# Norm sums streamed along the products that feed them, and seven block products in place of eight for gate and up

**Trace summary.** The page is one execution under the profiler, slowest core; times in us unless marked ns, Lnnn a source line. Parts: engine busy times, 40 slices in busy tenths (PEclk is TensorE's granted clock), DMA queues, the critical chain, the costliest instruction groups (busy, mean ns, idle before and its releaser), DMA issues. The chain is left out here.

```text
span 5163.6 us, 46563 instructions
## 1 busy us (share of the span) xinstructions
PE 4767.3 (92%) x19101; PEld 2426.8 (47%) x19101; DVE 1380.7 (27%) x2610; ACT 1003.7 (19%) x1773; POOL 516.4 (10%) x525
## 2 busy tenths in 40 slices
PE   7999999899999999989999998789989986899997
PEld 3444444344444444434444444344578842344443
DVE  2000000244444444323212100343056724100001
ACT  1000000144444444110000000322222213000001
POOL 0000000032222222200000000100033300000000
PEclk9999999999999999999999999999989988999998
DMA  2111111111111110112222111022111102888886
GB/s 83 37 37 41 41 41 40 38 44 36 36 39 38 35 38 15 37 47 84 74 65 90 53 39 35 18 61 60 33 67 51 60 25 95 317 301 303 307 305 207
DMA packets 334626, 435.39 MB, mean 84 GB/s; under 512 B 61536, under 2 KB 262990, under 8 KB 334416
## 3 DMA queue, kind: packets, MB, share of 16 engines
q1 hardware_dynamic: 328352, 410.40, 24.0%
q0 software_dynamic: 4752, 17.30, 1.4%
q10 hardware_dynamic: 1312, 4.72, 0.2%
HBM read 394.62 MB, written 33.57 MB: 83 GB/s over the span
## 5 line engine op out<-in xcount | busy, mean ns | idle before, releaser
L730 PE MATMUL bank<-hT,ring 128*128 128x512 f32 x1536 | 688.7, 603 | 26.0 <-ACT mix_r L813 14.2
L325 PE MATMUL bank<-hT,ring 128*128 128x512 f32 x1408 | 612.5, 596 | 19.5 <-DVE hT L272 19.5
L349 PE MATMUL bank<-ffn_hidden,ring 128*128 128x512 f32 x1408 | 608.1, 595 | 12.9 <-DMA ring<-in_w_ffn_down 12.0
L334 PE MATMUL bank<-hT,ring 128*128 128x512 f32 x1408 | 607.9, 592 | 0.0
L730 PEld LDWEIGHTS bank<-hT,ring 128*128 128x128 f32 x1536 | 290.8, 193 | 386.8 <-issue 341.7
L325 PEld LDWEIGHTS bank<-hT,ring 128*128 128x128 f32 x1408 | 268.1, 191 | 354.9 <-issue 333.8
L349 PEld LDWEIGHTS bank<-ffn_hidden,ring 128*128 128x128 f32 x1408 | 268.3, 191 | 350.5 <-issue 336.5
L334 PEld LDWEIGHTS bank<-hT,ring 128*128 128x128 f32 x1408 | 267.5, 190 | 336.7 <-issue 336.7
L377 DVE TENSOR_TENSOR ffn_hidden<-bank,temp 128x512 f32<-128x512 f32 x88 | 60.9, 692 | 1067.8 <-PE bank L334 1067.8
L368 ACT ACTIVATE temp<-bank 128x512 f32<-128x512 f32 x88 | 52.5, 597 | 1162.7 <-DVE ffn_hidden L377 594.7
L2376 PE MATMUL bank<-more,hidT 128*128 128x512 f32 x512 | 224.0, 595 | 12.7 <-ACT hidT L2406 12.7
(11 more groups left out here) (387 smaller groups left out, 5192.3 us busy)
## 6 DMA issues: line engine op xcount, KB each, us to landing
ring<-in_w_gate SPq DMA_DIRECT2D x64, 1024.0 KB, 7.1
more<-in_w_up SPq DMA_DIRECT2D x64, 1024.0 KB, 5.4
more<-in_w_down SPq DMA_DIRECT2D x64, 1024.0 KB, 4.9
ring<-in_w_ffn_gu SPq DMA_DIRECT2D x44, 1024.0 KB, 5.1
ring<-in_w_in SPq DMA_DIRECT2D x76, 512.0 KB, 3.8
ring<-in_w_mod SPq DMA_DIRECT2D x24, 1024.0 KB, 5.2
ring<-in_w_ffn_down SPq DMA_DIRECT2D x16, 1024.0 KB, 5.1
ring<-in_w_out SPq DMA_DIRECT2D x8, 1024.0 KB, 5.2
```

The lines of the kernel that those rows point to most:

```text
L325: last = T.matmul(k.bank[n][:, :], tile[:, a, c * P:(c + 1) * P], k.hT[:, a, h * HALF:(h + 1) * HALF], start=a == 0, stop=a == KC - 1)
L334: last = T.matmul(k.bank[4 + n % 2][:, :], tile[:, a, c * P:(c + 1) * P], k.hT[:, a, h * HALF:(h + 1) * HALF], start=a == 0, stop=a == KC - 1)
L349: last = T.matmul(k.bank[n][:, :], tile[:, a, c * P:(c + 1) * P], hidden[:, c0 + a, h * HALF:(h + 1) * HALF], start=c0 + a == 0, stop=c0 + ...
L730: last = T.matmul(b[:, :], tile[:, a, :], k.hT[:, a, h * HALF:(h + 1) * HALF], start=a == 0, stop=a == KC - 1)
```

**Old kernel.**

| what | before |
|---|---|
| median of 3 runs | 5167.73 us (5165.71 to 5169.98) |
| the profiled execution, its time and its span | 5165.2 us, 5163.6 us |
| TensorE matmul busy | 4767.3 us (92%) |
| VectorE busy | 1380.7 us (27%) |
| ScalarE busy | 1003.7 us (19%) |
| mean granted TensorE clock | 0.968 |
| mean DMA rate | 84 GB/s |

**Reference program.**

```python
FFN_RES = 0.5   # D_MODEL = 1024, D_FF = 2816
def _rmsnorm(x, g):
    y = x * lax.rsqrt(jnp.mean(x * x, axis=-1, keepdims=True) + EPS)
    return y * g
def _swiglu(h, w_gu, w_down):
    g, u = jnp.split(h @ w_gu, 2, axis=-1)
    return (jax.nn.silu(g) * u) @ w_down
# first block
x = x + FFN_RES * _swiglu(_rmsnorm(x, norm_ffn1), w_ffn1_gu, w_ffn1_down)
h = _rmsnorm(x, norm_mix)
...                       # recurrence and window attention on h @ w_in
x = x + y @ w_out
x = x + FFN_RES * _swiglu(_rmsnorm(x, norm_ffn2), w_ffn2_gu, w_ffn2_down)
# second block
c_in = rms_norm(ctx, norm1_g) * (1 + csc1) + csh1     # 256 context tokens
a_in = rms_norm(x, norm1_g) * (1 + sc1) + sh1
...                       # chunked delta rule and a small MLP
x = x + gt1 * (mixed @ w_out_2)
f_in = rms_norm(x, norm2_g) * (1 + sc2) + sh2         # router and 16 experts on f_in
...
```

**Modification.** Three things change together.

- From the second pass on, gate and up are each made as a 2x2 block product (2 column blocks of weights, 2 halves of tokens, 2 halves of depth) with 7 products of 4 matmuls in place of 8. VectorE adds the weight blocks of each tile (4 operations, into ring slot 2 and in place), adds the token blocks once per feed-forward (into `xT`, whose contents are written to DRAM before and read back for the down passes), and combines the products (7 operations per tile). Silu reads SBUF now, and gate and up have three PSUM banks each.
- The squares of the norms named mix, ffn2, lat and route are taken as each tile of the preceding product is added, and their sums are matmuls inside that product. The first half of tokens is scaled beside the last outputs. The outputs go in the order of token halves, and the first outputs of a feed-forward wait for single scaled tiles.
- The context is turned and normed between the first products of the second block, several barriers are gone, and the modulation tiles use ring slot 3 alone.

```diff
+MADE_BY = {"mix": ("x_added", "ffn1"), "ffn2": ("out_added", "mix"), "lat": ("x_added", "ffn2"), "route": ("out_added", "mix2")}
+ADDED = [(h, j * WCOL // P + c) for j in range(D // WCOL) for c, h in PAIRS]
+FIRST_HALF = ADDED.index((0, KC - 1))
+def sums_of(k, name, h):
+    return k.bank[(4 if MADE_BY[name][0] == "x_added" else 6) + h]
+def stream_pe(k, name, at):
+    s, T = k.s, k.pe
+    h, c = ADDED[at]
+    T.wait_ge(*s.at("rms_squared", name, h, c))
+    T.matmul(sums_of(k, name, h)[:, :], k.ones[:, :], k.squares[at % 2][:, :], start=c == 0, stop=c == KC - 1
+             ).then_inc(*s.up("rms_summed", name, h, c))
+def stream_act(k, name, dst, shift=None):
+    s, A = k.s, k.act
+    for at, (h, c) in enumerate(ADDED):
+        A.wait_ge(*s.at(*MADE_BY[name], c * P // WCOL, PAIRS.index((c % (WCOL // P), h))))
+        if at >= 2:
+            A.wait_ge(*s.at("rms_summed", name, *ADDED[at - 2]))
+        A.activation(k.squares[at % 2][:, :], k.xT[:, c, h * HALF:(h + 1) * HALF], ACT.Square
+                     ).then_inc(*s.up("rms_squared", name, h, c))
+        if at == FIRST_HALF:
+            root_act(k, name, 0)
+            if shift is not None:
+                shift_act(k, name, dst, 0, shift)
...
+def beside_dve(k, name, gain, n):
+    if n == 1:
+        invert_dve(k, name, 0)
+        scale_dve(k, name, k.hT, gain, 0, range(0, KC // 2))
+    elif n == 2:
+        scale_dve(k, name, k.hT, gain, 0, range(KC // 2, KC))
+def second_half(k, name, gain, shift=None):
+    root_act(k, name, 1)
+    if shift is not None:
+        shift_act(k, name, k.hT, 1, shift)
+    invert_dve(k, name, 1)
+    scale_dve(k, name, k.hT, gain, 1, range(KC))
 -PAIRS = [(c, h) for c in range(WCOL // P) for h in range(NH)]
+PAIRS = [(c, h) for h in range(NH) for c in range(WCOL // P)]
...
+FIRST, BY_S2, BY_S1, BY_S3, BY_12, BY_22, BY_S4 = range(7)
+BANK_OF_PRODUCT = (0, 1, 2, 1, 0, 1, 2)
+HK = KC // 2
+def weight_block(k, g, c, kh):
+    return weight_tile(k, g)[:, kh * HK:(kh + 1) * HK, c * P:(c + 1) * P]
+def weight_sum(k, g, m):
+    return k.ring[2][:, (2 * g + m) * HALF:(2 * g + m + 1) * HALF].rearrange("q (k n) -> q k n", k=HK)
+def token_block(k, kh, h):
+    return k.hT[:, kh * HK:(kh + 1) * HK, h * HALF:(h + 1) * HALF]
+def token_sum(k, m):
+    return k.xT[:, 2 * m - 2:2 * m, :].rearrange("q a (b n) -> q (a b) n", n=HALF)
...
+            sp.dma_start(weight_tile(k, g), wide[:, :, i * WCOL + g * FF:i * WCOL + g * FF + WCOL]
                          ).then_inc(*s.landed(f"ring_in{g}", name, "up", i))
+        if i == 0:
+            sp.wait_ge(*s.at("rms_scaled", name, 1, KC - 1))
+            sp.dma_start(k.x_kept, k.xT[:, :, :]).then_inc(*s.landed("x_out", name))
...
+            sp.wait_ge(*s.at("x_out", name))
+            sp.dma_start(k.xT[:, :, :], k.x_kept).then_inc(*s.landed("x_back", name))
...
-            elif i or name == "ffn2":
-                sp.wait_ge(*(s.at("down_full", name, i - 1, 3) if i else s.at("mod_weighed", MOD_TILES - 4)))
+                sp.wait_ge(*(s.at("down_used", name, i - 1, g) if i else s.at(full_of(g), name, FFN_PASSES - 1, BY_S4)))
+            elif i:
+                sp.wait_ge(*s.at("down_full", name, i - 1, 3))
...
+    def in_seven(i, g):
+        banks = k.bank[3 * g:3 * g + 3]
+        sides = ((weight_block(k, g, 0, 0), token_block(k, 0, 0)), (weight_sum(k, g, 1), token_sum(k, 2)),
+                 (weight_sum(k, g, 0), token_sum(k, 1)), (weight_block(k, g, 1, 0), token_sum(k, 3)),
+                 (weight_block(k, g, 0, 1), token_block(k, 1, 0)), (weight_block(k, g, 1, 1), token_sum(k, 4)),
+                 (weight_sum(k, g, 1), token_block(k, 1, 1)))
+        T.wait_ge(*s.at(f"ring_in{g}", name, "up", i))
+        for m, (rows, tokens) in enumerate(sides):
+            if m == FIRST:
+                if i > 1:
+                    T.wait_ge(*s.at("c_11", name, i - 1, g))
+                else:
+                    T.wait_ge(*(s.at("hidden_made", name, 0, 3) if g else s.at("gated", name, 0, 3)))
+            elif m == BY_S2:
+                T.wait_ge(*s.at("tokens_added", name, 2))
+                T.wait_ge(*s.at("weights_added", name, i, g, 2))
+                if i > 1:
+                    T.wait_ge(*s.at("c_21", name, i - 1, g))
+            elif m == BY_S1:
+                T.wait_ge(*s.at("weights_added", name, i, g, 1))
+                if i > 1:
+                    T.wait_ge(*s.at("c_12", name, i - 1, g))
+            elif m == BY_S3:
+                T.wait_ge(*s.at("tokens_added", name, 4))
+                T.wait_ge(*s.at("weights_added", name, i, g, 3))
+                T.wait_ge(*s.at("u_made", name, i, g))
+            elif m == BY_12:
+                T.wait_ge(*s.at("first_kept", name, i, g))
+            elif m == BY_22:
+                T.wait_ge(*s.at("v_made", name, i, g))
+            elif m == BY_S4:
+                T.wait_ge(*s.at("weights_added", name, i, g, 4))
+                T.wait_ge(*s.at("u_more", name, i, g))
+            for a in range(HK):
+                last = T.matmul(banks[BANK_OF_PRODUCT[m]][:, :], rows[:, a, :], tokens[:, a, :],
+                                start=a == 0, stop=a == HK - 1)
+            last.then_inc(*s.up(full_of(g), name, i, m))
...
+                    if g == 2 and a == cn // 2 and 4 * i + n:
+                        stream_pe(k, then, 4 * i + n - 1)
...
+    def add_tokens():
+        V.wait_ge(*s.at("x_out", name))
+        for m, (to, x, y, op) in enumerate(((1, token_block(k, 0, 1), token_block(k, 0, 0), ALU.subtract),
+                                            (2, token_block(k, 1, 1), token_sum(k, 1), ALU.subtract),
+                                            (3, token_block(k, 1, 1), token_block(k, 0, 1), ALU.subtract),
+                                            (4, token_block(k, 1, 0), token_sum(k, 2), ALU.subtract))):
+            if m in (1, 3):
+                V.wait_ge(*s.at("tokens_added", name, 1 if m == 1 else 2))
+            V.tensor_tensor(token_sum(k, to), x, y, op).then_inc(*s.up("tokens_added", name, to))
+    def add_weights(i, g):
+        V.wait_ge(*s.at(f"ring_in{g}", name, "up", i))
+        if i > 1:
+            V.wait_ge(*s.at(full_of(g), name, i - 1, BY_S4))
+        V.tensor_tensor(weight_sum(k, g, 0), weight_block(k, g, 1, 0), weight_block(k, g, 1, 1), ALU.add
+                        ).then_inc(*s.up("weights_added", name, i, g, 1))
+        V.wait_ge(*s.at("weights_added", name, i, g, 1))
+        V.tensor_tensor(weight_sum(k, g, 1), weight_sum(k, g, 0), weight_block(k, g, 0, 0), ALU.subtract
+                        ).then_inc(*s.up("weights_added", name, i, g, 2))
+        V.tensor_tensor(weight_block(k, g, 1, 0), weight_block(k, g, 0, 0), weight_block(k, g, 1, 0), ALU.subtract
+                        ).then_inc(*s.up("weights_added", name, i, g, 3))
+    def last_weights(i, g):
+        V.wait_ge(*s.at(full_of(g), name, i, BY_S2))
+        V.wait_ge(*s.at("weights_added", name, i, g, 2))
+        V.tensor_tensor(weight_sum(k, g, 1), weight_block(k, g, 0, 1), weight_sum(k, g, 1), ALU.subtract
+                        ).then_inc(*s.up("weights_added", name, i, g, 4))
+    def both(i, g, to, event, full, x, b):
+        V.wait_ge(*s.at(full_of(g), name, i, full))
+        V.tensor_tensor(to, k.bank[3 * g + b][:, :], x, ALU.add).then_inc(*s.up(event, name, i, g))
+    def times(i, n, c, h, x):
+        V.tensor_tensor(hidden_part(k, i, c, h), hidden_part(k, i, c, h), x, ALU.mult).then_inc(*s.up("hidden_made", name, i, n))
+    for n, (c, h) in enumerate(PAIRS):
+        V.wait_ge(*s.at("gated", name, 0, n))
+        V.wait_ge(*s.at("up_full", name, 0, n))
+        V.tensor_tensor(hidden_part(k, 0, c, h), k.bank[4 + n % 2][:, :], k.temps[n % 2][:, :], ALU.mult
+                        ).then_inc(*s.up("hidden_made", name, 0, n))
+        if n == 0:
+            add_tokens()
+    add_weights(1, 0)
+    if name == "ffn2":
+        modulate_dve(k, 1)
+    for i in range(1, FFN_PASSES):
+        V.wait_ge(*s.at("first_kept", name, i, 0))
+        if i > 1:
+            V.wait_ge(*s.at("c_12", name, i - 1, 0))
+        both(i, 0, k.u[0], "u_made", BY_S2, k.first[0], 1)
+        last_weights(i, 0)
+        add_weights(i, 1)
+        V.wait_ge(*s.at("u_made", name, i, 0))
+        both(i, 0, hidden_part(k, i, 1, 0), "v_made", BY_S3, k.u[0], 1)
+        V.wait_ge(*s.at("v_made", name, i, 0))
+        both(i, 0, hidden_part(k, i, 1, 1), "c_22", BY_S1, hidden_part(k, i, 1, 0), 2)
+        both(i, 0, k.u[0], "u_more", BY_S1, k.u[0], 2)
+        both(i, 0, hidden_part(k, i, 0, 0), "c_11", BY_12, k.first[0], 0)
         if name == "ffn2":
-            for m in (2 * i, 2 * i + 1):
-                modulate_dve(k, m)
+            modulate_dve(k, 2 * i)
+        V.wait_ge(*s.at("c_22", name, i, 0))
+        both(i, 0, hidden_part(k, i, 1, 0), "c_21", BY_22, hidden_part(k, i, 1, 0), 1)
+        V.wait_ge(*s.at("u_more", name, i, 0))
```

(148 more changed lines are left out.)

237 lines of the change are left out of this document (154 added, 83 removed).

**Outcome.** Run time went down by 4.2%.

| | before | after |
|---|---|---|
| median | 5168.29 us, 4 runs (5165.71 to 5169.98) | 4951.18 us, 4 runs (4945.25 to 4954.03) |
| the profiled execution's span | 5163.6 us | 4952.8 us |
| mean granted TensorE clock | 0.968 | 0.973 |

The ratio is 0.9579, 95% interval 0.9562 to 0.9595: 217 us, or 4.2%, faster. The forecast was 4955 us.

What follows compares the result with a forecast made beforehand. TensorE was taken to bound the kernel in gate and up. Removed records 131, norms and context 67, ring slot 12 and clock 4 sum to 214 us, so 4954 us; predicted 4955 us, range 4920 to 5000 us.

Steps and rivals of the forecast that it cites:

- The largest term: Gate and up: seven products remove 320 TensorE records, 139 us, less 8 us, leaving 131 us.
- 8 us for delays: Gate and up: 8 us taken off for token sums, modulation that delays a weight sum, and the longer tail.
- The 0.435 us of the forecast: Gate and up: time of one TensorE matmul record, taken as 612.5/1408 us.
- ready about one product before TensorE wants it: Seven-product tiles: each VectorE combination has one product of slack, 3.5 us, before its bank or operand is wanted.
- The rival of the forecast: VectorE's in-order chain holds each of 40 tiles by 6 us, returning 240 us, near 5190 us; slower overall given 0.03.
- ffn1, wait for the second half hidden: Before the first gate and up: the norm stays, but half of tokens first hides its 9.8 us.
- norm mix: Norm ahead of the mix product: no shift between the halves, 11 us saved.
- norm ffn2: Norm ahead of the second feed-forward: no shift between the halves, 11 us saved.
- norm lat with the context: Norm ahead of qkv: streamed, with context work taken between products, saves 28 us of 47 us.
- norm route: Norm ahead of the router: same form as lat, but its result is wanted whole, 7 us saved.
- ring slot of the down product: Down product: its 12.0 us wait for the ring slot that modulation held goes.
- The last few us: Whole kernel: fewer gaps mean less time at the lower clock, a few us, counted as 4 us.

**Why the prediction was right.**

The kernel went from 5168.3 to 4951.2 us; 4955 us was forecast. The largest term came out near its size for the reason that was given. That the total came within 4 us is in part luck: among the terms of the norms, one was 13 us too high, another 10 us too low and a third 6 us too high, and these errors nearly cancelled.

**The main cause: 320 matmul records fewer, with VectorE's work hidden behind the others.** The forecast took 139 us for the records removed from gate and up and gave back 8 us for delays, 131 us. With eight products put back alone, the kernel took 5087.6 us, so the seven are worth 136.4 us; by the gate and up stages of the traces it is 136.2 us. A tile (four 128x512 outputs from one 1 MB tile of weights) went from 27.47 to 24.03 us on TensorE, 7/8, with no idle time in it. Two small sizes were off and partly cancelled: a record (half of one float32 matmul) costs 27.47/64 = 0.429 us, so 320 of them are 137 us and not 139. The 0.435 us of the forecast is the gate row's busy time by its count. That quotient is not free of overlap: it counts the last 0.16 us of each tile twice (tiles last 27.63 us and start every 27.47 us), and it holds slower records behind the row's waits (29.37 us for the first 64 of the second feed-forward). And the 8 us given back for delays were about 1. The Trainium skill, page "FP8 and Floating Point Precision", section "TensorE Precision Notes", says that a true float32 matmul makes four passes through the array. The trace agrees: a 128x512 matmul, two records, takes 0.858 us, and an estimate from these four passes, 4 x 512 columns at 2.4 GHz, is 0.853 us. One product of four matmuls lasts 3.43 us, as long as five VectorE operations on 128x512 of 0.69 us.

**VectorE had room, and the room was at the right place.** The forecast said that each combination (a VectorE addition that turns products into outputs) is ready about one product before TensorE wants it. In the trace the tightest one in a gate tile, which the sixth product waits for, had 3.6 us of idle time ahead of it and was ready 2.4 us early, 0.7 of a product. With 16 more additions put there in each tile of the first feed-forward, the kernel took 5018.4 us, and TensorE waited 3.34 us in gate tiles and 1.4 us in up tiles. So there was slack for about ten more additions in a gate tile, an estimate from (9.71 - 3.34)/0.61, and not for any number: that run's VectorE was busy 342 us of a stretch of 525 us and yet held TensorE. The rival of the forecast, a VectorE chain that holds each of the 40 tiles by 6 us, did not come about. The Trainium skill, page "VectorE: DVE Perf Modes", section "The TRN2 errata — SBUF-src ops pay a fixed extra latency per instruction", gives (N+151)/0.96 ns for a float32 tensor_tensor addition; for 512 that is 691 ns, and the trace agrees with 0.68 to 0.69 us each. In the run with 16 more additions, these start every 0.61 us when nothing holds them (16 in 9.71 us).

**The norms: the sum was near, its parts were not.** The forecast gave 67 us to the norms and the context work and 12 us to a wait of the down product for a ring slot that the modulation held. The norms are named after what follows them: ffn1, mix, ffn2, lat (the qkv product) and route (the router). The stages between first matmuls show, in us, against what was forecast:

| term | forecast | measured |
|---|---|---|
| ffn1, wait for the second half hidden | 9.8 | 3.5 |
| norm mix | 11 | -1.9 |
| norm ffn2 | 11 | 12.4 |
| norm lat with the context | 28 | 32.4 (56.1 less 12.0 for the slot and less the 11.7 by which the stage behind it, with the context work, grew) |
| norm route | 7 | 17.1 |
| ring slot of the down product | 12 | 12.0 |

The 32.4 us carry an uncertainty of some 7 us, since the stage behind took between 920.1 and 927.6 us with the same code.

The step that failed is mix. The forecast gave it 11 us, as ffn2, with the remark that neither has a shift between the halves. Streaming the sums can remove at most the 1.58 + 1.39 = 2.97 us of waits ahead of them; most of 11 us had to come from the 11.84 us behind them, and so from a product that begins on the first half of tokens. The product of mix waits for both, since the norm writes `hT` re-ordered by sides of the grid, so that every 512-column operand holds tokens of both halves. TensorE's timeline around the norm, before, where it stood alone (L254 sums, L730 product), and after (L293 sums, L517 down product, L1004 product):

```profile
972.10 7.49 PE L254 MATMUL bank<-squares,ones 128*128 128x512 f32 x16 [1.58 <-ACT squares L233]
980.98 7.53 PE L254 MATMUL bank<-squares,ones 128*128 128x512 f32 x16 [1.39 <-ACT squares L233]
1000.34 29.30 PE L730 MATMUL bank<-hT,ring 128*128 128x512 f32 x64 [11.84 <-DVE hT L272]
```

```profile
912.92 2.00 PE L293 MATMUL bank<-squares,ones 128*128 128x512 f32 x2 [3.58 <-ACT squares L303]
914.72 3.60 PE L517 MATMUL bank<-ffn_hidden,ring 128*128 128x512 f32 x6
919.77 1.13 PE L293 MATMUL bank<-squares,ones 128*128 128x512 f32 x2 [1.45 <-ACT squares L303]
931.57 28.65 PE L1004 MATMUL bank<-hT,ring 128*128 128x512 f32 x60 [10.67 <-DVE hT L346]
```

Streaming took away 2.97 us of waits and brought 5.03 us into the product ahead. The 3.58 us of them come about because on VectorE the addition of that tile stands behind the scaling of the first half; the 1.45 us are the addition and the squaring of the last tile. The 11.84 us behind the sums became 10.67. In ffn1 (9.8 us forecast, 3.5 measured) another wait took over: the gate tile from DRAM landed 6.8 us after TensorE was free. Route (7 us forecast, 17.1 measured) was undersized, on the ground that the router's result is wanted whole: the router's matmuls on the first half run while the second is finished, and with a router that waits for both halves this stage is 9.6 us longer.

**What in the norms made the gain was named wrongly.** Except for ffn1, the forecast put it to the streaming of the sums. With the four norms put back by themselves behind the product and all else kept, the kernel took 4955.2 us (4960.6 us in a run in which two modulation results were overwritten): streaming is worth 4 to 9 us by these medians and 9 to 11 us by the four stages that hold these norms, hardly more than the noise of some 8 us in a ratio's interval. With streaming kept and the next products waiting for the whole norm, it took 4988.5 us: to start on the first half while the second is rooted, inverted and scaled is worth 37.3 us (34.7 us by the stages). A kernel with neither was not run, so it stays open what streaming would give without the early start. TensorE's context work placed ahead of the first qkv product cost 6.3 us. The 12.0 us of the slot are read from the trace, where that wait is gone, and not from a run of their own. Together that is some 60 to 65 of the 76 us that the rest of the change gives with eight products.

The remaining 12 to 17 us were not isolated. Part of them lies in the context's own norm, which held TensorE from 3200.8 to 3225.95 us in the kernel before, until the sums of lat could start (L204 turns the context rows, the L254 line here sums their squares):

```profile
3200.31 0.50 PE L1142 MATMUL bank<-ones,ffn_mod_acc 128*128 128x1 f32 x4
3207.57 3.65 PE L204 MATMUL bank<-ident,ring 128*128 128x128 f32 x16 [6.75 <-DMA ring<-in_ctx]
3212.52 5.80 PE L254 MATMUL bank<-squares,ones 128*128 128x256 f32 x16 [1.31 <-ACT squares L233]
```

With the norms by themselves and the context between the products, the sums of lat start 1.58 us behind the down product, and the context work with its waits takes about 11 us between the products: some 12.5 us less, by estimate, of which the placement gives the 6.3 us.

**The last few us** were given to the clock. The mean granted clock rose from 0.968 to 0.973; what that was worth was not measured by itself, and it is contained in the terms above.

**What to carry to other kernels.**

Where TensorE is bound by the number of matmuls and a tile has idle vector time, seven block products in place of eight can give their full 1/8, as here, where one product lasts as long as five of the vector operations that banks and operands wait for; count the slack at each wait in the queue's order, not the engine's share. Before moving the sums of a norm into the product ahead of it, let the product behind it begin on the half that is ready: here that gave 37 us, and the move 4 to 11 with it in place. Check first that the operand of that product holds only tokens of that half.

**What the runs showed of the hardware.**

A wait of TensorE can cost more than itself. In the run with 16 more additions, TensorE stood still 3.3 us ahead of the sixth product of each gate tile, and that product, 3.60 us long without a wait, took 5.08 to 6.77 us in nine of the ten. In one of them the granted clock was 0.53 from 242.6 to 249.3 us, which is nearly all at the lower of the engine's two levels, 1.2 GHz. Behind the first such wait, 3.31 us long, the product took 3.70 us and the clock was 1.00, so the length of the wait alone does not decide it. After the 1.41 us waits of the up tiles it took 3.70 us, and the clock was 1.00, 2.4 GHz, from 271.5 to 275.0 us. The slower products add about 18 us over the ten gate tiles to the 47.5 us of waiting. The same shows in the run whose products wait for the whole norm: behind the 10.47 us wait ahead of qkv 16 records took 8.82 us in place of 7.03, at a granted clock of 0.80.

The stage from qkv to the end of the delta rule took 920.1 to 927.6 us in four kernels with the same code there, so a difference of 7 us in that stage says nothing. The two ends of that range differ in the clock and not in the waits: 7876 matmul records kept TensorE busy for 823.3 us at a granted clock of 0.96 and for 830.6 us at 0.94.
